# Transposing the normalised latents by DMA instead of TensorE, in an eight-core transformer block

**Profiler page.** One profiled execution on the slowest core, in us unless ns is written; L12 is line 12 of the kernel. 1 busy time (PEld: TensorE's weight loads), 2 busy tenths in 40 slices (PEclk: granted clock), 3 DMA queues, 4 the chain that ended last, 5 costly groups with the idle time before them and its releaser, 6 DMA issues.

```text
span 2814.1 us, 53521 instructions; the slowest of 8 cores (2807.3 to 2814.1 us)
## 1 busy us (share of the span) xinstructions
PE 2718.5 (97%) x18530; PEld 1414.4 (50%) x18530; DVE 1404.7 (50%) x2576; ACT 1123.1 (40%) x2000; POOL 160.3 (6%) x139
## 2 busy tenths in 40 slices
PE   5799999999999999999999999999999999999998
PEld 2454333333333458888888444444444444444443
DVE  3673377895877968888877232240021012102106
ACT  3682588777775137777788000030000000000002
POOL 1021000000000000000000000000000100000000
PEclk9999999999999999999999999999999999999999
DMA  7477176566556863432234999966837558573682
GB/s 202 151 210 140 43 118 119 111 116 120 113 97 121 159 145 55 85 85 55 47 81 43 187 166 173 161 115 83 105 50 85 63 73 105 60 96 44 82 109 120
DMA packets 343521, 301.91 MB, mean 107 GB/s; under 512 B 90848, under 2 KB 307936, under 8 KB 335968
## 3 DMA queue, kind: packets, MB, share of 16 engines
q0 software_dynamic: 213200, 147.43, 42.0%
q1 hardware_dynamic: 130064, 151.06, 19.1%
HBM read 383.49 MB, written 50.33 MB: 154 GB/s over the span
## 4 chain that ended last, share of the span: by engine, by line
PE 91%; issue 3%; DVE 2%; ACT 2%; DMA 2%; DVEq 0%; ACTq 0%; POOL 0%; SPq 0%; POOLq 0%
PE ps L108 50%; PE ps L646 16%; PE ps L761 5%; PE ps L747 4%; PE ps L729 4%; PE ps L643 3%; PE ps L561 3%; PE ps L665 3%; PE ps L683 2%; DMA arena<-w_ck 1%; PE ps L552 1%; DMA arena<-x_all 1%; ACT arena L983 1%; DVE arena L1285 1%; ACT arena L1015 0%
## 5 line engine op out<-in xcount | busy, mean ns | idle before, releaser
L108 PE MATMUL ps<-arena 128*128 128x512 bf16 (+1 forms) x8128 | 1470.4, 339 | 8.9 <-DVE arena L1353 4.5
L108 PEld LDWEIGHTS ps<-arena 128*128 128x128 bf16 x8128 | 720.1, 98 | 729.7 <-issue 16.0
L646 PE MATMUL ps<-arena 128*128 128x512 bf16 x2048 | 462.7, 379 | 2.3 <-ACT arena L961 1.6
L1172 DVE TENSOR_SCALAR_CACHE_REDUCE arena<-arena 128x512 bf16<-128x512 f32 (+7 forms) x160 | 418.0, 2613 | 50.2 <-DMA arena<-arena 30.5
L983 ACT ACTIVATE arena<-ps,arena 128x512 bf16<-128x512 f32 x576 | 361.0, 691 | 121.3 <-PE ps L665 121.3
L1015 ACT ACTIVATE arena<-ps 128x512 bf16<-128x512 f32 x576 | 338.2, 599 | 102.3 <-PE ps L747 75.1
L1036 ACT ACTIVATE arena<-ps 128x512 f32<-128x512 f32 x88 | 52.5, 597 | 795.9 <-PE ps L108 795.9
L1353 DVE TENSOR_TENSOR arena<-ps,arena 128x512 bf16<-128x512 f32 x88 | 60.9, 692 | 541.9 <-PE ps L108 541.8
L646 PEld LDWEIGHTS ps<-arena 128*128 128x128 bf16 x2048 | 190.6, 98 | 246.6 <-issue 34.5
L1285 DVE TENSOR_TENSOR arena<-arena 128x512 bf16<-128x512 bf16 x576 | 233.3, 419 | 62.4 <-ACT arena L1015 40.4
L761 PE MATMUL ps<-arena 128*128 128x129 bf16 x2304 | 229.5, 221 | 12.0 <-DVE arena L1285 11.0
(11 more groups left out here) (136 smaller groups left out, 1547.1 us busy)
## 6 DMA issues: line engine op xcount, KB each, us to landing
arena<-w_in POOLq DMA_DIRECT2D x22, 2048.0 KB, 22.0
arena<-x_all SPq DMA_DIRECT2D x38, 1024.0 KB, 7.1
arena<-w_ff_gate POOLq DMA_DIRECT2D x22, 1024.0 KB, 15.5
arena<-w_ff_up POOLq DMA_DIRECT2D x22, 1024.0 KB, 20.4
arena<-w_ff_down POOLq DMA_DIRECT2D x12, 1536.0 KB, 22.2
g_s<-arena SPq DMA_DIRECT2D x64, 256.0 KB, 3.7
arena<-g_s SPq DMA_DIRECT2D x64, 256.0 KB, 9.9
v_s<-arena SPq DMA_DIRECT2D x32, 256.0 KB, 3.2
```

Source lines behind the costliest of these rows:

```text
L108: last = pe.matmul(out, lhsT=lhsT(kc), rhs=rhs(kc), start=kc == 0, stop=kc == n - 1)
L646: mm = pe.matmul(ps[6 + u % 2][:, :], lhsT=WF[u // 8 % 2][:, kc, c * 128:(c + 1) * 128], rhs=xnT[:, kc, th * 512:(th + 1) * 512], start=kc ...
L1172: dve.tensor_scalar(out=Mtm[:, 0:nk], in0=sc[:, 0:nk], scalar1=mid[:, c], scalar2=0.0, op0=ALU.is_gt, op1=ALU.add, accum_out=cnt[:, cc]).t ...
```

**Timings so far.**

| what | value |
|---|---|
| time, median of 3 | 2819.0 us (2815.04 to 2823.2) |
| the profiled execution's own time | 2815.14 us |
| its span, slowest core | 2814.1 us (cores 2807.3 to 2814.1) |
| granted TensorE clock, mean of a core | 0.994 to 0.996 |
| PE busy | 2718.5 us, 97% |
| DVE / ACT busy | 1404.7 us, 50% / 1123.1 us, 40% |
| L574, the latents' transposes on PE | 128 instructions, 12.7 us busy, 5.2 us idle before them |
| L552, the transposes of x on PE | 512 instructions, 36.8 us busy |
| the chain that ended last | PE 91%, issue 3%, DVE 2%, ACT 2%, DMA 2% |

**Computes.**

```python
def rms_norm(x, g):
    xf = x.astype(jnp.float32)
    y = xf * lax.rsqrt(jnp.mean(xf * xf, axis=-1, keepdims=True) + EPS)
    return (y * g.astype(jnp.float32)).astype(x.dtype)

xn = rms_norm(h, norm1_g[l])                       # x: (2, 4096, 2048)
proj = xn @ w_in[l]
z_a, q, c_kv, q_idx, k_idx, w_idx, gates = jnp.split(proj, cuts, axis=-1)
y_a = spatial_gating_unit(jax.nn.gelu(z_a), ...)
y_b = indexer_sparse_attention(q, rms_norm(c_kv, kv_norm_g[l]), q_idx, k_idx, w_idx, w_uk[l], w_uv[l])
g_a, g_b = jnp.split(jax.nn.sigmoid(gates), 2, axis=-1)
h = h + (g_a * (y_a @ w_oa[l]) + g_b * (y_b @ w_ob[l])) @ w_out[l]
hn = rms_norm(h, norm2_g[l])
h = h + (jax.nn.silu(hn @ w_ff_gate[l]) * (hn @ w_ff_up[l])) @ w_ff_down[l]
return rms_norm(h, final_g)
```

**Modification.** The latents' transposes leave TensorE and become DMA transposes from SBUF to SBUF, issued by SyncE after the load of x tile T+10 (the last ten after all loads). The copies of ScalarE out of PSUM are gone, `cn` has four buffers in place of two, and the `c_d` store waits for the four new semaphores.

```diff
-    cn = [V(118 * KB + s * KB, [512], BF16) for s in range(2)]
+    cn = [V(a * KB, [512], BF16) for a in (114, 115, 118, 119)]
...
-    p_ct, a_ct = sem("p_ct"), sem("a_ct")
+    d_ct = sems("d_ct", 4)
...
     def sp_program():
+        def turn_latents(T):
+            sp.wait_ge(v_cn, T + 1)
+            sp.dma_start_transpose(out=cT0[:, :, T * 128:(T + 1) * 128], in_=cn[T % 4]).then_inc(d_ct[T % 4], 16)
+
         for T in range(32):
...
             sp.dma_start(out=xt[T % NXT], in_=x_all[T * 128:(T + 1) * 128, :]).then_inc(d_xt[T % NXT], 16)
             if T == 0:
                 sp.dma_start(out=g1, in_=g1bc_d).then_inc(d_g1, 16)
+            if T >= 10:
+                turn_latents(T - 10)
...
-        sp.wait_ge(a_ct, 32)
+        for T in range(22, 32):
+            turn_latents(T)
+        for s in range(4):
+            sp.wait_ge(d_ct[s], 128)
         sp.dma_start(out=c_d, in_=cT0).then_inc(d_cs, 16)
...
         for k in range(-1, 37):
-            if 0 <= k - 5 < 32:
-                T = k - 5
-                pe.wait_ge(v_cn, T + 1)
-                if T:
-                    pe.wait_ge(a_ct, T)
-                for cc in range(4):
-                    last = pe.transpose(out=psb[6][:, cc * 128:(cc + 1) * 128], in_=cn[T % 2][:, cc * 128:(cc + 1) * 128], identity=identb[:])
-                last.then_inc(p_ct, 1)
...
+        pe.wait_ge(v_cn, 32)
         pe.wait_ge(g_xo, 8)
...
-            if 0 <= k - 5 < 32:
-                T = k - 5
-                act.wait_ge(p_ct, T + 1)
-                act.copy(out=cT0[:, :, T * 128:(T + 1) * 128], in_=psb[6][:, 0:512].rearrange("p (a b) -> p a b", a=4)).then_inc(a_ct, 1)
...
-                if T >= 2:
-                    dve.wait_ge(p_ct, T - 1)
-                dve.scalar_tensor_tensor(out=cn[T % 2], in0=ps[2 + T % 4][:, :], scalar=rsc[:, T:T + 1], in1=kvg, op0=ALU.mult, op1=ALU.mult).then_inc(v_cn, 1)
+                if T >= 4:
+                    dve.wait_ge(d_ct[T % 4], 16 * (T // 4))
+                dve.scalar_tensor_tensor(out=cn[T % 4], in0=ps[2 + T % 4][:, :], scalar=rsc[:, T:T + 1], in1=kvg, op0=ALU.mult, op1=ALU.mult).then_inc(v_cn, 1)
```

**Outcome.** New time over old: 1.0038, so close to no change.

The changed kernel takes 2831.26 us (median of 5 runs, 2827.45 to 2834.29), against 2819.0 us (2815.04 to 2823.2). The ratio is 1.0038, 95% interval 1.0026 to 1.0051: slower by about 0.4%. Executions in which the cores of a die ran at a lower granted clock than the rest (2862 us and more) are left out of every time and ratio here. The profiled execution took 2831.26 us; its slowest core spans 2830.2 us (cores 2811.9 to 2830.2), and the mean of the eight cores' spans is 2819.6 us, against 2811.0 before. The two profiled executions are typical in this: over all five executions of the changed kernel that mean is 2819.6 to 2820.7 us, and over 15 later ones of the kernel before 2809.3 to 2815.1 us, 2811.4 us on average.

A forecast was written before the change was run, and what follows sets the result against it. In the first 235 us TensorE looked like the limit, but VectorE's loop ends together with it. A gain of about 4 us and a DMA cost of about 5 us net gave 2820 us, range 2808 to 2838 us.

The forecast's parts named there:

- the side that had a chance of 0.31: Whole kernel: slower by over 0.3%; the chance of a change within 0.3% was 0.56, of faster by over 0.3% 0.13.
- minus 4 plus 5: Whole kernel: about 4 us gained from TensorE's freed time, about 5 us net lost to DMA contention, so 2820 us.
- The gain is small, as VectorE ends at the same time as TensorE.: Plain iterations of the first 235 us: x transposes still wait for VectorE, almost nothing gained; about 4 us in all.
- Iterations with index keys: Iterations where TensorE alone is late: about 6 of them give back 0.3 us each, or 2 us.
- The end of the pipeline gains 1.2 us, and perhaps 0.5 more.: Before the first projection: TensorE still waits for the last latents, 1.2 us gained; perhaps 0.5 us from the last iterations.
- The rival named beside the forecast: Under contention each transpose holds the queue 5 us or more, delaying x tiles or `cn`: about 2840 us; no separate chance.
- The middle costs 4 to 8 us, about 5 net.: From 148 to 168 us, DMA engines full: four or so transposes at 1 to 2 us each, partly hidden by x buffers.
- The later store of the latents has slack.: The later `c_d` store: some 20 us of slack behind 72 us of projections.

**Why the prediction was right and wrong.**

The forecast was 2820 us, no measurable change; measured were 2831.26 us against 2819.0 us, slower by 0.38% (0.26 to 0.51%). The time lies in the stated range, but the loss is clear of the noise, and on the side that had a chance of 0.31.

The main cause of the loss is that the DMA transposes share the 16 DMA engines with the load of the first half of the projection weights. In the stretch from 148 to 184 us, on the slowest core, a transpose took 15.2 us to land and an x tile 12.7 us instead of 9.4 us. Tiles 20 to 25 of the 32 took 32.8 us instead of 26.6 us on the mean core (the mean of the eight cores): 6.2 of the 8.2 us by which the mean core is late at the start of the fill. With that weight load moved to the start of the kernel, and nothing else changed, the same tiles took 25.7 us and a transpose landed in 5.6 us; with the same move in the kernel before they took 25.9 us. The whole time did not come back with it, as the early load delays the first x tiles by about 3 us in either kernel.

On the mean core the forecast was minus 4 plus 5, or 1 us more, and 8.6 us were measured: 0.1 up to tile 20, 6.2 in the next five tiles, 0.4 back up to the last tile, 0.9 up to the first projection, 1.4 in the projections and 0.4 in all that follows. The loss of 12.3 us in the time itself is larger still, as that is the slowest core's.

*The gain is small, as VectorE ends at the same time as TensorE.* Right. The forecast said that removing 0.39 us from TensorE in a plain iteration frees nothing, since the x transposes wait for VectorE's normalisation of x. A plain iteration takes 4.84 us before and after, and 4.8 us also in a kernel that has no transposes of the latents on any engine. Iterations with index keys went from 6.5 to 6.3 us; 0.3 us had been forecast.

*The end of the pipeline gains 1.2 us, and perhaps 0.5 more.* Right only where nothing disturbs. From the last normalisation of x to the first projection the kernel before takes 17.2 us; the changed kernel with the second half of the weights held back takes 15.9 us, so the gain is 1.3 us. The changed kernel itself takes 18.1 us. This is the step that failed: the forecast took the last latents as ready when they were before, and did not ask what the second weight load, issued at that very moment, does to the transposes. It makes them land late, the last latents wait up to 3.3 us for a `cn` buffer, and TensorE stands still for 4.8 to 7.3 us ahead of the projections, where 3.5 us are left if the weights are held back. This stretch is 2.2 us longer than it could be, more than the gain of 1.3 us. The rival named beside the forecast, x tiles late for seven tiles or `cn` not free in time, at 2840 us, had both mechanisms, at a larger size; it did not say where `cn` would be missing.

*TensorE's clock was left out.* After that pause TensorE runs at the lower granted clock for a while. The 320 matmuls of the projections and what surrounds them took 71.2 us on the mean instead of 69.8 us: 1.4 us more. On core 0, for one, the granted clock is 0.74 from 240 to 250 us, where it was 1.00 before, and the same stretch of work took 70.9 us instead of 69.1 us. Three cores, the slowest among them, had such a drop in the kernel before as well; after the change all eight have it.

*The middle costs 4 to 8 us, about 5 net.* The size was nearly right: 6.2 us on the mean core. The reason given was right in its first part: the DMA engines are full there, and the x tiles, not the `cn` buffers, were late. The forecast priced a transpose at 1 to 2 us, and by an estimate from two runs it takes 1.1 to 1.2 us of all 16 engines: their share in that stretch rose from 54.7% to 78.0% with seven transposes, when no weights were loading. What the forecast did not have is that the weights gained from it: their load landed 32.5 us after its issue instead of 38.1 us. So part of what the x tiles lost went to the weights, and not to the transposes. Of the Trainium skill the page "DMA: Bandwidth & Descriptors", section "Queues, rings and completion order", says that each DMA engine takes turns between the queues that have work for it, a whole packet at a time. By that rule, a queue whose packets became four times as many for the same bytes (906 and then 3830, 6.52 and 6.38 MB) gets fewer bytes per turn beside a queue of weights, and the weights get more of the engine; the trace agrees in both. It does not show single turns. Whether the same transposes would cost less in a queue of their own, so that no x tile stands behind one, was not tried. A transpose of 128 x 512 landed in 2.4 to 4.9 us with nothing else in flight, in some 5 to 9 us between x loads, and in 9 to 19 us beside the first weight load.

*The rest.* The time is that of the slowest core, and that lies 10.6 us over the mean core after, 3.1 us before. Part of it is seen: the first projection starts between 236.0 and 243.9 us, where it was 231.6 to 234.8 us, as the collisions hit the cores unequally; on two cores, the slowest among them, VectorE lost 1.7 us at tile 13 to a copy of GpSimd, and 1.7 us more to the clock behind it. The slowest core also lost some 7 us to its end after the fill had started, with four drops of the granted clock on the way where the slowest core before had one; what brings these about was not tried, and stays open.

*The later store of the latents has slack.* Right. It was issued at 250.6 us instead of 235.7 us on the slowest core. GpSimd waited 8.8 us for it before it issued the fill's first weights, and TensorE not at all.

**What to carry to other kernels.**

Before moving work off an engine, ask in that very stage which loop ends last: a step whose next user waits for another engine anyway is free, however large its busy time. The transposes moved to the DMA engines cost nothing beside the x loads and 6.2 us beside a weight load of another queue, so lay each new small-packet DMA beside every large load that runs at the same time, at the end of the stage too. A pause on the busiest engine can be paid for twice, as its clock may come back later than its work: here the projections took 1.4 us more behind it.

**What the runs showed of the hardware.**

GpSimd's copy and VectorE's normalisation of x, which reads two tensors in SBUF, exclude each other for a whole operation. VectorE's normalisation of x (2.35 us) took 4.02 us when GpSimd's copy (1.89 us) began 0.01 us ahead of it, and GpSimd's copy took 4.04 us when it began 0.06 us behind. The page "SBUF — State Buffer" of the Trainium skill, section "SBUF: two separate sides", states this as an exclusive lock on a shared pair of ports, which the first to start keeps for its whole instruction. By that rule one of the two is longer by what the other has left, and the trace agrees to 0.2 us: 1.67 us longer where 1.88 us were left, and 2.15 us where 2.29 us were. In the changed kernel two cores had it the other way at a distance of 0.03 us (VectorE noted 0.03 us ahead, 4.06 and 4.07 us long), so the order of starts in the trace is no finer than that. The surprise was how little it takes to turn the order round, 0.07 us: with no transposes of the latents it fell the dear way, at 1.7 us each time, in three iterations of every core, and in the kernel before in none of them.

That the clock can drop behind a single short wait was also unexpected. With no transposes of the latents, behind a wait of 2.01 us, 15 matmuls took 5.09 us at a mean granted clock of 0.66; with four transposes that nothing reads added ahead of a wait of 1.78 us, 15 took 3.40 us. But a wait is not enough: on another core of the kernel without them, 15 matmuls took 3.40 us behind a wait of 2.00 us. At that tile the clock dropped on four cores of eight without the added transposes and on none with them, in one execution of each.
